# A hybrid decoder layer on eight cores: one modulation chunk ahead of the second half of x, its squares one tile later, the first tile split in two, and no masks for blocks that a core's queries cannot see

## The chip, the cores and the metric

The kernel runs on the 8 cores of one Trainium2 chip (two dies of four cores). Each core has its own engines: TensorE (PE, with PEld for its weight loads), VectorE (DVE), ScalarE (ACT), GpSimd (POOL) and SyncE (SP), which only issues transfers here. The metric is the device time of the slowest core in microseconds (us). The cores do not talk to each other: each computes 128 of the 1024 rows of the output and everything that these need.

## The reference

Cut to what matters here; all tensors are float32, S = D = 1024.

```python
mod = silu(c) @ w_ada + b_ada                 # shift1, scale1, gate1, shift2, scale2, gate2
h = rms_norm(x, norm_attn) * (1 + scale1) + shift1
q_sb, k_sb, v_sb, c_q, c_kv, k_rope = split(h @ w_in)
# group 1, "stick", 8 heads of 64: queries t see keys s < t
z = q_sb @ k_sb.T * 64 ** -0.5
log_1m = where(strict, log_sigmoid(-z), 0)
after = cumsum(log_1m, reverse=True) - log_1m
o_sb = where(strict, exp(log_sigmoid(z) + after), 0) @ v_sb
# group 2, "latent", 4 heads of 128 + 64 (the 64 turned by position): keys s <= t
q = rope(rms_norm(rms_norm(c_q) @ w_q_up));  kv = rms_norm(c_kv) @ w_kv_up
o_mla = softmax(where(causal, q @ k.T, -inf)) @ v_mla
x = x + gate1 * (concat(rms_norm(o_sb), rms_norm(o_mla)) @ w_out)
h = rms_norm(x, norm_ffn) * (1 + scale2) + shift2
return x + gate2 * ((silu(h @ w_gate) * (h @ w_up)) @ w_down)
```

## The kernel before, in words

Every product is made of three TensorE passes: each float32 operand is split into a high part (ScalarE copies it to fp32r) and a low part (VectorE subtracts), and high x high, high x low and low x high are summed in PSUM (`three`, L1436 to L1438). So each chunk of weights costs a ScalarE copy (`split`, L570 for the early weights, L580 for the late ones) and a VectorE subtraction (L927, L931).

The tokens of each core are ordered backwards from its own block of 128 rows: block 0 is its own, blocks 1 to 7 are the earlier ones as far as there are any, and the rest are blocks that its queries must not see. `past` holds 0 or -1e30 for each block.

Each engine runs its own list of instructions in the order in which it is written; semaphores join the lists. No scheduler moves anything. The stages, in TensorE's order:

1. **Modulation and keys, first half of the tokens** (`keys(0, kt)`, kt = 0 to 7). x comes transposed in 8 pieces of 512 KB (`load_x`, pieces 0 to 3 for the first 512 tokens, 4 to 7 for the rest), w_ada's first third in 8 chunks of 1 MB (`load_ada1`, four buffers, so chunk j waits for the product with chunk j - 4), w_k in two chunks of 1 MB. Chunk j gives shift and scale for channel tile j: TensorE `ada1_rows(j)` (L1471), VectorE copies the row (`ada1_row`, L965), TensorE turns it (`modulation`, L1482), VectorE adds the bias. Tile j of h is then VectorE `scaled_x` (L984), ScalarE `modulated` (L606, the high part), VectorE `h_low` (L990), and TensorE `keys(0, j)`, 12 products of 512 columns. The norm needs each token's mean square: ScalarE squares each piece of x (`squares`, L595), VectorE adds them (L946, L997, L1025), TensorE sums over channels (`token_squares`, L1453), VectorE makes the mean, GpSimd the root (L490), VectorE a diagonal (L958), TensorE spreads it (`spread_roots`, L1459). All this is woven into one loop on each engine; the squares of the second half stand between the tiles of the first. Filler products keep TensorE busy at the start (`warm`, counts in `WARM`).
2. Keys of the second half, the values (V), the queries and c_q (Q), c_kv and k_rope (E), from about 72 us to 170 us. In the middle of Q stand 16 products of one column (`modulation_columns`, L1550).
3. Attention, about 170 to 260 us. The stick heads: scores into PSUM on top of a mask (`mask`, a product of the identity with 0 or -1e30), ScalarE sigmoids, VectorE a scan, a product (L1171, L1177), turns, and the product with V. Between them lies the preparation of the latent heads: GpSimd turns k_rope (`rotary_key`, L509 to L518), GpSimd takes roots, VectorE scales queries (`latent_queries`, L1240 on). Then the latent heads' scores, again on top of a mask, softmax, and the products with the latents.
4. Output product, second norm, feed-forward: 37 chunks of 1 MB through a ring of nine buffers. SP issues each when TensorE has used the chunk nine before it (`pe_late`, L450).

The mask of a stick pair takes six products: for each of two heads the own block (128 columns, L1572), three blocks (384 columns, L1573) and four blocks (512 columns, L1575). A latent head takes three.

Of the kernel before, what the change touches and what calls it, by code (L numbers as in the profile page):

```python
# [17 lines left out]
P = 128  # L18
# [53 lines left out]
WARM = 24, 10, 4, 30, 20  # L72
# [68 lines left out]
def build(nc, io):  # L141
# [11 lines left out]
    mask_past = at("mask_past", [P, NT - 1, P], BF16, 1.75)  # L153
# [128 lines left out]
    def pair(b):  # L282
# [9 lines left out]
        pe_late silu_g t_done t_mm tT_h tT_l y_mm y_done y_out group_share dve act""".split()  # L292
# [58 lines left out]
    def _(sp):  # L351
# [43 lines left out]
        load_early(1)  # L395
        for n in range(4, 8):
            load_x(n)
        load_ada1(6)
# [68 lines left out]
    def _(pool):  # L467
# [54 lines left out]

        def key_roots(n):
            t0 = ([0] + KEY_GROUPS)[n]
            inverse_root(KN_ROW, MH * (KEY_GROUPS[n] - t0), MH * t0)
# [13 lines left out]
        def query_zeros():  # L539
# [4 lines left out]
            pool.wait_ge(sem["qr_zero"], 1)  # L544

# [17 lines left out]
    def _(act):  # L563
        A = nc.scalar.activation

# [44 lines left out]
        split(0)  # L610
        act.wait_ge(sem["mod1_add"], 1)
        for j in range(KD):
            modulated(0, j)
            if j == 2:
                split(1)
                squares(4)
                squares(5)
            elif j == 3:
                squares(6)
                squares(7)  # L620
            elif j == 6:
                roots_out()
# [296 lines left out]
    def _(dve):  # L919
        V = nc.vector  # L920
        ch = Chain(dve, sem["dve"])

        def split(i):
# [84 lines left out]
        for j in range(KD):  # L1008
# [3 lines left out]
            if j == 0:  # L1012
                h_low(0, 1)
# [4 lines left out]
            if j == 2:  # L1018
                split(1)
                add_squares(1)  # L1020
            elif j == 3:
# [4 lines left out]
            elif j == 4:  # L1026
                token_means(1)
            elif j == 5:
# [32 lines left out]
        def rotary_angles(part):  # L1061
# [117 lines left out]
        def side(what, g):  # L1179
# [18 lines left out]
            else:  # L1198
                c = slice(BANK * g, BANK * (g + 1))
                V.tensor_tensor(KRL[:, c], b, KRH[:, c], ALU.subtract).then_inc(sem["side_v"], 1)  # L1200
# [227 lines left out]
    def _(pe):  # L1428
# [17 lines left out]
        pe.wait_ge(sem["x_sq"], 3)  # L1446
        warm(WARM[0])

        def token_squares(hf):
# [4 lines left out]
            last.then_inc(sem["ssq_mm"], 1)  # L1454

# [29 lines left out]
        def keys(hf, kt):  # L1485
# [3 lines left out]
            pe.wait_ge(sem["w_l"], I_K + kt // 4 + 1)  # L1489
# [9 lines left out]
        token_squares(0)  # L1499
        warm(WARM[1], 0)  # L1500
# [4 lines left out]
        for kt in range(KD):  # L1505
# [7 lines left out]
            if kt == 4:  # L1513
                token_squares(1)
            elif kt == 5:
# [53 lines left out]
        def mask(bank, hf, kind):  # L1569

            if hf == 0:
# [465 lines left out]
```

## Time and profile before

| | |
|---|---|
| median of 3 runs | 392.24 us (392.08 to 393.0) |
| the profiled execution | 393.39 us |
| its spans | 388.0 to 391.4 us; the slowest is core 1 |
| busy on core 1 | PE 354.7 us (91%), DVE 277.1 us (71%), ACT 202.7 us (52%), POOL 41.1 us (11%) |
| moved on core 1 | 82.18 MB, 210 GB/s over the span |

A span runs from a core's first to its last instruction; the time also holds what lies around it, here 2.0 us. Core 1 is shown unless a row says otherwise. In a timeline the first number is the start in us from the core's first instruction, the second the duration; rows of equal form that follow each other are merged (x2 and so on), and the bracket says how long the engine sat idle before, and what released it. A float32 product that is not split shows as two TensorE instructions. The durations of products overlap, so the distance of two starts is what one costs.

### The profile page before, as it was taken

To read this page: it belongs to the slowest core of one execution; us is meant where nothing else is said; L and a number is where in the kernel's file an instruction comes from. 1 tells how busy PE (TensorE), PEld (TensorE's weight loads), DVE (VectorE), ACT (ScalarE), POOL (GpSimd) and SP (SyncE) were. 2 spreads that over 40 slices of the span, in tenths; PEclk is the share of its full clock that TensorE was granted. 3 is DMA by queue.
4 is the path that set the end of the run, shared out by engine and by line. 5 is a ranking of instruction groups with operands and counts; after the bars stand their busy time and mean duration, and the time that the engine had idled before them with its cause. 6 is when DMAs were issued, how large, how long until landed. Compare 5 with 4: busy or idle time off the path is not lost.

```text
span 391.4 us, 5168 instructions; the slowest of 8 cores (388.0 to 391.4 us)
## 1 busy us (share of the span) xinstructions
PE 354.7 (91%) x2053; PEld 286.1 (73%) x2053; DVE 277.1 (71%) x309; ACT 202.7 (52%) x251; POOL 41.1 (11%) x39
## 2 busy tenths in 40 slices
PE   0769689999999999999998979989969999999995
PEld 0536456888888899988665758789846888888884
DVE  0464374995996232459899975676868988898982
ACT  2330521635005132227875876776768678777850
POOL 2010001000000000010398350130000000000000
PEclk9989987999999999999999999999999999999999
DMA  6999930853837050720751063066999999999931
GB/s 178 328 335 326 340 125 0 323 182 131 303 124 281 2 158 38 248 113 17 276 214 55 0 216 110 0 199 216 301 335 351 338 345 347 350 345 346 301 148 54
DMA packets 16455, 82.18 MB, mean 210 GB/s; under 512 B 2096, under 2 KB 2224, under 8 KB 10032
## 3 DMA queue, kind: packets, MB, share of 16 engines
q1 hardware_dynamic: 16432, 81.86, 61.3%
q8 instruction: 16, 0.26, 0.3%
q14 instruction: 7, 0.06, 0.1%
HBM read 81.33 MB, written 0.52 MB: 209 GB/s over the span
## 4 chain that ended last, share of the span: by engine, by line
PE 70%; DVE 13%; DMA 6%; issue 5%; ACT 2%; POOL 2%; SPq 1%; POOLq 0%; DVEq 0%; ACTq 0%
PE ps L1436 19%; PE ps L1438 18%; PE ps L1437 18%; DMA x_in<-xT 6%; DVE left L1171 3%; PE ps L1432 3%; PE ps L1564 3%; PE ps L1444 2%; POOL rms L490 1%; PE ps L1471 1%; DVE WL L927 1%; DVE sq_sum L997 1%; DVE beta L1177 1%; PE ps L1550 1%; ACT sq L595 1%
## 5 line engine op out<-in xcount | busy, mean ns | idle before, releaser
L931 DVE TENSOR_TENSOR dL<-draw,dH 128x2048 fp32r<-128x2048 f32 x36 | 81.0, 2288 | 10.3 <-ACT dH L580 10.3
L580 ACT ACTIVATE dH<-draw 128x2048 fp32r<-128x2048 f32 x36 | 67.3, 1916 | 3.5 <-DMA draw<-down 2.8
L1436 PE MATMUL ps<-WH,hH 128*128 128x512 f32 (+1 forms) x128 | 45.0, 352 | 0.5 <-DVE low L1133 0.5
L1438 PE MATMUL ps<-WH,hL 128*128 128x512 f32 (+1 forms) x128 | 44.7, 349 | 0.0
L1437 PE MATMUL ps<-WL,hH 128*128 128x512 f32 (+1 forms) x128 | 44.7, 349 | 0.0
L490 POOL TENSOR_TENSOR rms<-ms,nhalf 128x1 f32<-128x1 f32 (+3 forms) x12 | 16.6, 1388 | 217.0 <-DVE ms L939 209.1
L1436 PE MATMUL ps<-dH,h2H 128*128 128x512 f32 x88 | 35.8, 407 | 1.5 <-DVE h2L L1395 1.5
L1438 PE MATMUL ps<-dH,h2L 128*128 128x512 f32 x88 | 34.5, 392 | 0.0
L1437 PE MATMUL ps<-dL,h2H 128*128 128x512 f32 x88 | 34.3, 390 | 0.0
L927 DVE TENSOR_TENSOR WL<-raw,WH 128x2048 fp32r<-128x2048 f32 (+4 forms) x14 | 25.8, 1841 | 11.5 <-ACT WH L570 11.4
L1436 PE MATMUL ps<-hH,WH 128*128 128x512 f32 x64 | 27.3, 426 | 3.5 <-DVE hL L990 3.5
L570 ACT ACTIVATE WH<-raw 128x2048 fp32r<-128x2048 f32 (+4 forms) x14 | 21.3, 1528 | 17.2 <-DMA raw<-w_k 10.8
L1436 PEld LDWEIGHTS ps<-WH,hH 128*128 128x128 f32 x128 | 24.0, 188 | 3.3 <-DVE low L1133 0.8
L1438 PE MATMUL ps<-hH,WL 128*128 128x512 f32 x64 | 26.3, 411 | 0.0
L1437 PE MATMUL ps<-hL,WH 128*128 128x512 f32 x64 | 26.1, 408 | 0.0
L1437 PEld LDWEIGHTS ps<-WL,hH 128*128 128x128 f32 x128 | 24.0, 188 | 2.5
L1438 PEld LDWEIGHTS ps<-WH,hL 128*128 128x128 f32 x128 | 24.0, 188 | 2.5
L606 ACT ACTIVATE hH<-x_in,mod 128x512 fp32r<-128x512 f32 x16 | 11.4, 721 | 26.2 <-DVE x_in L984 26.2
L1171 DVE TENSOR_TENSOR_SCAN left<-omb 128x1023 f32<-128x1023 f32 x8 | 19.8, 2480 | 4.4 <-ACT omb L670 4.4
L1436 PEld LDWEIGHTS ps<-dH,h2H 128*128 128x128 f32 x88 | 16.5, 188 | 5.4 <-DVE dL L931 1.3
L1436 PEld LDWEIGHTS ps<-hH,WH 128*128 128x128 f32 x64 | 12.8, 199 | 8.9 <-DVE hL L990 4.4
L1438 PEld LDWEIGHTS ps<-dH,h2L 128*128 128x128 f32 x88 | 16.5, 188 | 3.7
(268 smaller groups left out, 756.5 us busy)
## 6 DMA issues: line engine op xcount, KB each, us to landing
draw<-gu SPq DMA_DIRECT2D x22, 1024.0 KB, 10.6
draw<-down SPq DMA_DIRECT2D x11, 1024.0 KB, 12.6
ada<-ada SPq DMA_DIRECT2D x8, 1024.0 KB, 16.8
ada<-ada SPq DMA_DIRECT2D x16, 512.0 KB, 4.9
gate_w<-ada_g SPq DMA_DIRECT2D x16, 512.0 KB, 6.8
x_in<-xT SPq DMA_DIRECT2D x8, 512.0 KB, 11.1
draw<-wout SPq DMA_DIRECT2D x4, 1024.0 KB, 5.7
raw<-w_q SPq DMA_DIRECT2D x4, 896.0 KB, 7.2
```

What stands on the lines that cost most here:

```text
L490: G.tensor_tensor(rms[:, row, at0:at0 + n], ms[:, row, at0:at0 + n], nhalf[:, 0:n], ALU.pow).then_inc(sem["pow_done"], 1)
L570: A(WH[s][:, 0:width(i)], raw[s][:, 0:width(i)], ACT.Copy).then_inc(sem["w_h"], 1)
L580: A(late_high(j)[:], draw[j % NR][:], ACT.Copy).then_inc(sem["d_h"], 1)
L606: A(hH[:, hf, j, :], x_in[:, j, c], ACT.Identity, bias=mod1[:, j:j + 1]).then_inc(sem["hH_done"], 1)
L927: V.tensor_tensor(WL[s][:, 0:width(i)], raw[s][:, 0:width(i)], WH[s][:, 0:width(i)], ALU.subtract).then_inc(sem["w_l"], 1)
L931: V.tensor_tensor(dL[j % NR][:], draw[j % NR][:], late_high(j)[:], ALU.subtract).then_inc(sem["d_l"], 1)
L1171: V.tensor_tensor_scan(l[:, 1:S], x[:, 0:S - 1], x[:, 0:S - 1], 1.0, ALU.mult, ALU.bypass).then_inc(sem["s_scan"], 1)
L1432: return nc.tensor.transpose(out, src, ident[:])
L1436: mm(out, lhs[0], rhs[0], start=first, stop=False, skip_group_check=shared)
L1437: mm(out, lhs[0], rhs[1], start=False, stop=False, skip_group_check=shared)
L1438: return mm(out, lhs[1], rhs[0], start=False, stop=last, skip_group_check=shared)
L1564: last = mm(ps[:, b, 0:c.stop - c.start], l, w[:, kt % 2, c], start=(kt == 0 and k == 0), stop=(kt == KD - 1 and k == 2))
```

## The change

It has four parts.

- **SP's queue.** Modulation chunk 6 is issued ahead of pieces 4 to 7 of x instead of behind them.
- **The weave of the first stage.** On ScalarE the squares of pieces 4 and 5 move from behind the split of w_k's second chunk to behind the high part of tile 3, those of 6 and 7 from behind tile 3 to behind tile 4, and the copy of the spread roots to behind tile 7. VectorE's adds, mean and diagonal and TensorE's `token_squares(1)` and `spread_roots(1)` move back by one tile in the same way.
- **The first tile.** Filler is cut from 24 and 10 products to 15, 6 and 5; `token_squares(0)` stands ahead of the first modulation product; mean and diagonal stand ahead of the modulation on VectorE; the split of w_k's first chunk is made in two halves, of which `keys(0, 0)` and `keys(0, 1)` need the first.
- **Masks.** Only the own block is masked by a product. For the stick heads the values of blocks out of reach are multiplied by 0 as V leaves PSUM (`valid`). For the latent heads the otherwise unused row 64 of KRL holds 0 or -1e30 for each key (written by GpSimd) and the same row of QR2 holds 1, so that the product L1731, which is there anyway, adds the mask.

```diff
-WARM = 24, 10, 4, 30, 20
+WARM = 15, 6, 5, 30, 20
@@ SP
         load_early(1)
+        load_ada1(6)
         for n in range(4, 8):
             load_x(n)
-        load_ada1(6)
         load_ada1(7)
@@ GpSimd, rotary_key, after the last of its steps
+            pool.wait_ge(sem["masks"], 1)
+            row, one = [x.unsqueeze(2).broadcast_to([P - ROPE, NT, P]) for x in (past[ROPE:P, :], ones[ROPE:P, 0:NT])]
+            G.tensor_tensor(KRL[ROPE:P, :].rearrange("p (t n) -> p t n", t=NT), row, one, ALU.mult).then_inc(sem["kr_done"], 1)
+            pool.wait_ge(sem["kr_done"], 3)
@@ GpSimd, query_zeros
+            G.memset(QR2[ROPE:ROPE + 1, :, :].bitcast(F32), 1.0).then_inc(sem["qr_zero"], 1)
+            pool.wait_ge(sem["qr_zero"], 2)
@@ ScalarE
+        def split_first_rows():
+            act.wait_ge(*early_fill(0))
+            A(WH[0][:, 0:2 * BANK], raw[0][:, 0:2 * BANK], ACT.Copy).then_inc(sem["first_h"], 1)
+            A(WH[0][:, 2 * BANK:4 * BANK], raw[0][:, 2 * BANK:4 * BANK], ACT.Copy).then_inc(sem["w_h"], 1)
...
-        split(0)
+        split_first_rows()
...
             if j == 2:
                 split(1)
+            elif j == 3:
                 squares(4)
                 squares(5)
-            elif j == 3:
+            elif j == 4:
                 squares(6)
                 squares(7)
-            elif j == 6:
+            elif j == 7:
                 roots_out()
...
-            A(VS[:, m, :], ps[:, m, :], ACT.Copy).then_inc(sem["v_odd"], 1)
+            act.wait_ge(sem["masks"], 1)
+            A(VS[:, m, :], ps[:, m, :], ACT.Copy, scale=valid[:, m:m + 1]).then_inc(sem["v_odd"], 1)
@@ VectorE
+        token_means(0)
         ada1_row(0)
+        roots_diagonal(0)
+        split_first_rows(0)
         modulation(0)
-        token_means(0)
-        roots_diagonal(0)
-        split(0)
...
-                V.tensor_copy(mask_past[:], past[:, 1:NT].unsqueeze(2).broadcast_to([P, NT - 1, P])).then_inc(sem["masks"], 1)
+                V.tensor_scalar(valid[:], past[:], 0.0, None, ALU.is_ge).then_inc(sem["masks"], 1)
...
-            V.tensor_copy(VS[:, m, :], ps[:, m, :]).then_inc(sem["v_even"], 1)
+            dve.wait_ge(sem["masks"], 1)
+            V.tensor_scalar(VS[:, m, :], ps[:, m, :], valid[:, m:m + 1], None, ALU.mult).then_inc(sem["v_even"], 1)
@@ TensorE
-        ada1_rows(0)
+        warm(WARM[0])
         token_squares(0)
         warm(WARM[1], 0)
+        ada1_rows(0)
+        warm(WARM[2], 0)
         modulation(0)
         spread_roots(0)
...
-            if kt == 4:
+            if kt == 5:
                 token_squares(1)
-            elif kt == 5:
+            elif kt == 6:
                 spread_roots(1)
...
-                mask(b + hf, hf, M_CAUSAL)
-                three(out, (QNH[:, h, :], QNL[:, h, :]), (KNH[:, h, c], KNL[:, h, c]), False, False, shared=True)
+                if hf == 0:
+                    mask_own_block(b, M_CAUSAL)
+                three(out, (QNH[:, h, :], QNL[:, h, :]), (KNH[:, h, c], KNL[:, h, c]), hf == 1, False, shared=True)
```

On ScalarE, from the split of w_k's first chunk (`WH_89`) to the copy of the spread roots (`bc`), before; `hH` is the high part of a tile, `sq_sum` and `sq` are squares of pieces 4 to 7:

```order
L570 ACTIVATE WH_89<-raw_77 128x2048
L606 ACTIVATE hH<-x_in,mod_63 128x512 x3
L570 ACTIVATE WH_90<-raw_78 128x2048
L595 ACTIVATE sq_sum<-x_in 128x1024
L595 ACTIVATE sq_103<-x_in 128x1024
L606 ACTIVATE hH<-x_in,mod_63 128x512
L595 ACTIVATE sq_102<-x_in 128x1024
L595 ACTIVATE sq_103<-x_in 128x1024
L606 ACTIVATE hH<-x_in,mod_63 128x512 x3
L600 ACTIVATE bc<-ps 128x512
```

The same stretch of the change:

```order
L576 ACTIVATE WH_89<-raw_77 128x1024
L577 ACTIVATE WH_89<-raw_77 128x1024
L619 ACTIVATE hH<-x_in,mod_63 128x512 x3
L583 ACTIVATE WH_90<-raw_78 128x2048
L619 ACTIVATE hH<-x_in,mod_63 128x512
L608 ACTIVATE sq_sum<-x_in 128x1024
L608 ACTIVATE sq_103<-x_in 128x1024
L619 ACTIVATE hH<-x_in,mod_63 128x512
L608 ACTIVATE sq_102<-x_in 128x1024
L608 ACTIVATE sq_103<-x_in 128x1024
L619 ACTIVATE hH<-x_in,mod_63 128x512 x3
L613 ACTIVATE bc<-ps 128x512
```

The fourth `hH`, tile 3, now stands ahead of the first pair of squares, and the fifth ahead of the second pair; the copy to `bc` has one tile more ahead of it.

On TensorE, the first stick pair's mask and scores before:

```order
L1572 MATMUL ps<-mask_own,identb 128x128
L1573 MATMUL ps<-mask_past,identb 128x384
L1575 MATMUL ps<-mask_past,identb 128x512
L1572 MATMUL ps<-mask_own,identb 128x128
L1573 MATMUL ps<-mask_past,identb 128x384
L1575 MATMUL ps<-mask_past,identb 128x512
L1592 MATMUL ps<-KH,QPH 128x512 x2
```

And in the change:

```order
L1599 MATMUL ps<-mask_own,identb 128x128 x2
L1615 MATMUL ps<-KH,QPH 128x512 x2
L1615 MATMUL ps<-KL,QPH 128x512 x2
L1615 MATMUL ps<-KH,QPL 128x512 x2
L1615 MATMUL ps<-KH,QPH 128x512 x2
```

Four of six mask products are gone, here and in three more stick pairs; each of the four latent heads loses two of three.

## Rows read from the trace of the kernel before

**Rows 1.** Chain that ended last, by engine, from the page.
```profile
PE 70%; DVE 13%; DMA 6%; issue 5%; ACT 2%; POOL 2%; SPq 1%; POOLq 0%; DVEq 0%; ACTq 0%
```

**Rows 2.** Spans and mean granted TensorE clock of two cores.
```profile
core 1: 391.4 us, clock 0.983
...
core 5: 390.6 us, clock 0.978
```

**Rows 3.** Timeline of TensorE, core 1, first stage and the first product of V.
```profile
27.50 0.50 PE L1436 MATMUL ps<-hH,WH 128*128 128x512 f32 x1
...
45.86 0.50 PE L1436 MATMUL ps<-hH,WH 128*128 128x512 f32 x1 [3.55 <-DVE hL L990]
...
56.59 0.58 PE L1482 MATMUL ps<-per_group,ada_row 128*128 128x1 f32 x4 [1.31 <-DVE ada_row L965]
...
61.32 0.63 PE L1438 MATMUL ps<-hH,WL 128*128 128x512 f32 x1
61.74 0.63 PE L1436 MATMUL ps<-hH,WH 128*128 128x512 f32 x1
...
93.52 0.39 PE L1436 MATMUL ps<-WH,hH 128*128 128x512 f32 x1
93.75 0.39 PE L1437 MATMUL ps<-WL,hH 128*128 128x512 f32 x1
```

**Rows 4.** Timeline of ScalarE, core 1, first stage.
```profile
39.79 1.91 ACT L570 ACTIVATE WH<-raw 128x2048 fp32r<-128x2048 f32 x1 [5.05 <-DMA raw<-w_k]
...
43.36 1.06 ACT L595 ACTIVATE sq<-x_in 128x1024 f32<-128x1024 f32 x1 [0.42 <-DMA x_in<-xT]
...
49.24 1.06 ACT L595 ACTIVATE sq<-x_in 128x1024 f32<-128x1024 f32 x1 [2.99 <-DVE sq_sum L997]
```

**Rows 5.** Timeline of VectorE, core 1, first stage.
```profile
45.06 0.75 DVE L990 SCALAR_TENSOR_TENSOR hL<-x_in,mod,hH 128x512 fp32r<-128x512 f32 x1 [6.46 <-ACT hH L606]
...
51.72 2.55 DVE L997 TENSOR_TENSOR sq_sum<-sq_sum,sq 128x1024 f32<-128x1024 f32 x2
54.30 0.69 DVE L1025 TENSOR_TENSOR sq_sum<-sq_sum 128x512 f32<-128x512 f32 x1
```

**Rows 6.** Modulation chunks: all issues of L363, and time to landing of the last.
```profile
L363 SPq DMA_DIRECT2D ada<-ada x8: 328/614/4127, 5.9 to 35.8; - x8
...
ada<-ada SPq DMA_DIRECT2D x2, 1024.0 KB, 17.9
```

**Rows 7.** Busy times from 27.5 to 45.9 us, core 1; last columns DMA share, GB/s.
```profile
27.50:45.90 18.40, 14.21 (x114) 9.95 (x113) 6.64 (x16) 6.80 (x7) 0.00 (x0) 1.00 1.01 333
```

**Rows 8.** First product of V in TensorE's timeline, core 0.
```profile
89.11 0.39 PE L1436 MATMUL ps<-WH,hH 128*128 128x512 f32 x1
```

**Rows 9.** Busy times from 140 to 150 us, core 5; PEclk stands third from the end.
```profile
140.00:150.00 10.00, 10.00 (x51) 9.44 (x50) 2.10 (x4) 1.54 (x2) 0.00 (x0) 0.66 0.39 122
```

**Rows 10.** Chain that ended last, in order of time, second half of the first stick mask.
```profile
170.20 0.16 PE ps L1573
170.36 0.22 PE ps L1575
```

**Rows 11.** Timeline of VectorE, core 1, attention.
```profile
192.25 0.17 DVE L1154 TENSOR_SCALAR ms<-ssx 128x4 f32<-128x4 f32 x1 [1.24 <-ACT junk L690]
...
215.04 1.40 DVE L1240 SCALAR_TENSOR_TENSOR qtok<-qtok,rms,rows 128x192 f32<-128x192 f32 x4
```

**Rows 12.** Timeline of TensorE, core 1, last turn of the softmax weights.
```profile
257.89 1.06 PE L1432 MATMUL ps<-ident,pm 128*128 128x128 f32 x8 [1.59 <-DVE pTL L1262]
```

**Rows 13.** Timeline of GpSimd, core 1, attention.
```profile
201.02 3.14 POOL L514 TENSOR_TENSOR krc<-krn,trig 128x512 f32<-128x512 f32 x1
...
213.84 3.89 POOL L490 TENSOR_TENSOR rms<-ms,nhalf 128x4 f32<-128x4 f32 x2 [1.73 <-DVE ms L939]
218.22 0.52 POOL L543 MEMSET QR<- 64x512 f32 x1 [0.49 <-DVE qrot L1248]
228.75 1.64 POOL L490 TENSOR_TENSOR rms<-ms,nhalf 128x8 f32<-128x8 f32 x1 [10.01 <-DVE ms L939]
230.47 1.90 POOL L533 TENSOR_TENSOR kn<-kn,rms 128x1024 f32<-128x1024 f32 x1
```

**Rows 14.** Timeline of ScalarE, core 1: V's copies, and a copy with a scale column.
```profile
134.52 0.60 ACT L649 ACTIVATE VS<-ps 128x512 f32<-128x512 f32 x1 [0.76 <-PE ps L1438]
...
207.38 0.72 ACT L705 ACTIVATE ckTH<-ps,cols 128x512 fp32r<-128x512 f32 x1
```

**Rows 15.** Timeline of ScalarE, core 1, one of the last chunks of weights.
```profile
374.60 1.92 ACT L580 ACTIVATE dH<-draw 128x2048 fp32r<-128x2048 f32 x1 [1.44 <-DMA draw<-down]
```

More of the change, by code:

```diff
@@ L152, in build @@
     mask_own = at("mask_own", [P, 2, P], BF16, 1.25)
-    mask_past = at("mask_past", [P, NT - 1, P], BF16, 1.75)
+    valid = at("valid", [P, NT], F32, 1.75)
     cq = at("cq", [P, QR], F32, 3.5)
@@ L291, in build @@
         m_max m_exp m_tr p_h p_l ctx_mm ctx_h ctx_l up_mm om_done om_sq mix_mm mix_h mix_l out_mm x2_done x2_sq diag2_done h2_mm h2_h h2_f h2_l d_h d_l
-        pe_late silu_g t_done t_mm tT_h tT_l y_mm y_done y_out group_share dve act""".split()
+        first_h first_l pe_late silu_g t_done t_mm tT_h tT_l y_mm y_done y_out group_share dve act""".split()
     sem = {n: ctx.enter_context(nc.semaphore(n)) for n in names}
@@ L921, in _, with split_first_rows @@
         ch = Chain(dve, sem["dve"])
+        def split_first_rows(part):
+            c = slice(2 * BANK * part, 2 * BANK * (part + 1))
+            dve.wait_ge(sem["w_h"] if part else sem["first_h"], 1)
+            V.tensor_tensor(WL[0][:, c], raw[0][:, c], WH[0][:, c], ALU.subtract).then_inc(sem["w_l"] if part else sem["first_l"], 1)
         def split(i):
@@ L1012, in _ @@
             if j == 0:
+                split_first_rows(1)
                 h_low(0, 1)
@@ L1019, in _ @@
                 split(1)
+            elif j == 3:
                 add_squares(1)
-            elif j == 3:
+            elif j == 4:
                 add_squares(2)
@@ L1199, in side @@
                 c = slice(BANK * g, BANK * (g + 1))
-                V.tensor_tensor(KRL[:, c], b, KRH[:, c], ALU.subtract).then_inc(sem["side_v"], 1)
+                V.tensor_tensor(KRL[0:ROPE, c], b[0:ROPE], KRH[0:ROPE, c], ALU.subtract).then_inc(sem["side_v"], 1)
         def key_sums(g):
@@ L1454, in token_squares @@
             last.then_inc(sem["ssq_mm"], 1)
+        pe.wait_ge(sem["x_sq"], 3)
+        warm(WARM[0])
+        token_squares(0)
+        warm(WARM[1], 0)
         def spread_roots(hf):
@@ L1488, in keys @@
             pe.wait_ge(sem["hL_done"], KD * hf + kt + 1)
-            pe.wait_ge(sem["w_l"], I_K + kt // 4 + 1)
+            if kt < 2:
+                pe.wait_ge(sem["first_l"], 1)
+            else:
+                pe.wait_ge(sem["w_l"], I_K + kt // 4 + 1)
             w = hl(I_K + kt // 4, (4, 512))
@@ L1498, in _ @@
         ada1_rows(0)
-        token_squares(0)
-        warm(WARM[1], 0)
+        warm(WARM[2], 0)
         modulation(0)
@@ L1567, in _, with mask_own_block @@
         last.then_inc(sem["q_mm"], 1)
-        def mask(bank, hf, kind):
-            if hf == 0:
-                mm(ps[:, bank, 0:P], identb[:], mask_own[:, kind, :], start=True, stop=False, skip_group_check=True)
-                mm(ps[:, bank, P:BANK], identb[:], mask_past[:, 0:3, :].rearrange("p t n -> p (t n)"), start=False, stop=False, skip_group_check=True)
-            else:
-                mm(ps[:, bank, :], identb[:], mask_past[:, 3:7, :].rearrange("p t n -> p (t n)"), start=True, stop=False, skip_group_check=True)
+        def mask_own_block(bank, kind):
+            mm(ps[:, bank, 0:P], identb[:], mask_own[:, kind, :], start=True, stop=False, skip_group_check=True)
         def stick_scores(i):
@@ L1584, in stick_scores @@
             for e in range(2):
-                for hf in range(2):
-                    mask(2 * e + hf, hf, M_STRICT)
+                mask_own_block(2 * e, M_STRICT)
             for hf in range(2):
@@ L1591, in stick_scores @@
                         o = slice(SBD * e, SBD * (e + 1))
-                        last = mm(ps[:, 2 * e + hf, :], q[o, i, :], k[o, i, c], start=False, stop=(n == 2), skip_group_check=True)
+                        last = mm(ps[:, 2 * e + hf, :], q[o, i, :], k[o, i, c], start=(hf == 1 and n == 0), stop=(n == 2), skip_group_check=True)
             last.then_inc(sem["s_qk"], 1)
@@ L1721, in scores @@
                 pe.wait_ge(sem["act"], 3)
+                pe.wait_ge(sem["qr_zero"], 2)
+                pe.wait_ge(sem["kr_done"], 3)
             elif h >= 2:
```

6 lines of the change are left out of this document (2 added, 4 removed).

## The prediction, written before the change was run

> **What bounds the kernel now.** I read the chain that ended last first: TensorE holds 70% of it [rows 1], so what counts is what TensorE waits for or issues in vain. Then the cores: a metric that is the slowest of eight needs to know whether one core is slow for a reason of its own. Core 1 has 391.4 us and core 5 has 390.6 [rows 2], but they lose their time in different places. The first product of V, which ends the stage that this change rearranges, starts at 93.52 on core 1 [rows 3] and at 89.11 on core 0 [rows 8]. Core 1's own timeline shows why: in the sixth tile, `keys(0, 5)`, two products stand 0.42 apart, where those of V stand 0.23 apart [rows 3], so TensorE ran there at its lower level, 1.2 GHz. Core 5 loses later: from 140 to 150 us its granted clock is 0.66 although TensorE is busy all the time [rows 9]. At half speed in two thirds of those 10 us it loses about 3.4 us of work. The slowest core is thus either one with a half-speed stretch in the first stage or one with it near `modulation_columns`.
>
> In the first stage TensorE follows other engines. `keys(0, 3)` starts at 45.86 after 3.55 idle, released by VectorE's low part [rows 3]. VectorE had itself been idle 6.46, for ScalarE's high part [rows 5]. ScalarE had the split of w_k's second chunk from 39.79 to 41.70, then the squares, the second of which ends at 44.42 [rows 4]. Transfers are the other limit: from 27.5 to 45.9 us they move 333 GB/s at a share of 1.01 [rows 7]. The end of the program follows TensorE as well: a late weight chunk is awaited for only 1.44 us [rows 15], and late chunks are issued at TensorE's pace, so what is gained ahead of them moves them too.
>
> The profiled execution took 393.39 us, core 1's span and 2.0 around it; the median of the three is 1.15 below it. My sum goes by the execution, and then the 1.15 comes off.
>
> **The change, part by part.**
>
> *Queue and weave, core 1.* The high part of tile 3 now follows the split: it starts at 41.7 and takes about 0.65 (44.42 to 45.06, [rows 4, 5]); VectorE's low part takes 0.75 [rows 5]. `keys(0, 3)` then starts at about 43.2 instead of 45.86. Next late are the squares. One chunk of 1 MB now goes ahead of x, which is 3.15 us at 333 GB/s [rows 7], so the square that started at 43.36 [rows 4] starts at about 46.5 and ends at 47.6. The high part of tile 4 stands behind it: 48.25, low part 49.0, and `keys(0, 4)` runs its twelve products of 0.23 until 51.8. Queued behind the squares on ScalarE are the high parts, and TensorE waits for these.
>
> `keys(0, 5)` stands behind the product with the last modulation chunk. That chunk was issued at 35.8 and landed 17.9 later [rows 6], at 53.7; it stays the last transfer of this set, so I leave it there. With about 1.0 for the product `keys(0, 5)` starts at 54.7. Before, its fourth product stood at 61.74 [rows 3], so at 0.42 each it began near 60.4. VectorE's adds (2.55 and 0.69, [rows 5]) come behind the last squares; these need the first add, which is late with them, so all are done near 56.1 instead of 54.99. The turn of the modulation follows the adds by 1.6, as now (54.99 to 56.59, [rows 3, 5]); that gives 57.7, then `token_squares(1)` and at 59.2 `keys(0, 6)`, to 62.0. In its shade run mean and root; diagonal, spread and low part make the last tile start at about 63.9 by my estimate, so it ends at 66.6. Before, it ended 96 products of 0.23 ahead of V, at 71.4 [rows 3]. Gain on core 1: 4.8 us, of which nearly 3 is the half-speed stretch that I take not to come back there.
>
> On core 0 the same subtraction gives 67.0 for the end before [rows 8]. Its walk has the same last transfer and ends at 65.5 to 66.6; I take a gain of 1.6 us for the cores without the half-speed stretch. Bounds: 0, if the later squares take back what tile 3 gains, and 3, if TensorE meets no wait behind chunk 7.
>
> *First tile.* Fewer fillers, the mean ahead of the modulation and the split in halves bring `keys(0, 0)` from 27.50 [rows 3] to 25.3 to 26.0. I count nothing: tiles 0 to 2 are done sooner, and then tile 3 waits for w_k's second chunk, whose split already waits 5.05 us on the transfer [rows 4]. That wait is the cover. If the fillers' loss brings half speed, the same wait swallows about 2.3 us of it. SP now waits for the third modulation product before it issues x's second half; the queue has work until w_k lands, so this costs nothing here, and 1 us at most.
>
> *Masks.* In a stick score two halves lose 0.16 and 0.22 each [rows 10], 0.76 per pair. For pairs 0 and 1 this lies on TensorE's path until VectorE waits for ScalarE's squares behind it at 192.25; that wait is only 1.24 [rows 11], so of 1.52 some 1.25 arrives. Pairs 2 and 3 are scored while VectorE sets the pace and give nothing. Each latent head loses about 0.39, four heads 1.55, where TensorE is dense; the last turn waits 1.59 on VectorE [rows 12], which follows the scores, so it comes some 1.6 sooner. Sum 2.9; bounds 0.8 (latent heads alone, half of it swallowed by that wait) and 3.2.
>
> *What the masks cost elsewhere.* GpSimd writes 64x1024 into KRL, an operation of which the trace has no row. It starts when GpSimd comes free at 212.1, ahead of the roots at 213.84, which have 1.73 idle before them. The near row is 128x1024 in 1.90; the far one 128x512 in 3.14, beside VectorE's scans and products [rows 13], so 6.3 for its length. I take 1.9 to 2.3, by the row of the same length: the roots move by 0.2 to 0.5 and with them VectorE's queries at 215.04 [rows 11]; cost 0.3. At 6.3 it would cost some 4 us, the upper bound; the lower is 0.
>
> The Trainium skill (SBUF — State Buffer, "SBUF: two separate sides") says that VectorE and GpSimd share a port pair that one instruction holds to its end, against VectorE's operations with two SBUF inputs. The two rows of GpSimd agree: the slow one lies beside such products, the fast one does not. By that rule the write runs at the near row's speed as long as VectorE is at reductions there, and it would meet the two-input queries only if it came late.
>
> The memset of QR2's row stands ahead of 10.01 idle [rows 13]: nothing. V's copies take a scale column: 0.72 for 0.60 [rows 14], in the shade of TensorE's 0.76 lead; uncovered it would be eight times 0.12, 1 us. VectorE's `valid` replaces a larger cast where it has slack: nothing.
>
> **The sum.** Cores that lose near 140 us: 390.6 less 1.6, less 2.9, plus 0.3 is 386.4. Core 1: 391.4 − 4.8 − 2.6 = 384.0, and with the second stretch, which any core can draw, 387.4. The slowest of eight: 386.5. With 2.0 around it that is 388.5 for an execution like the profiled one, and 387.3 for the median. I predict 387.2 us.
>
> **The rivals.** By 0.3%, about 1.2 us, a measurement tells this kernel from no change.
>
> 1. *The half-speed stretch of the first stage stays or moves.* TensorE still waits ahead of tiles 4 and 5, on ScalarE and on chunk 7. Core 1 then keeps about 2 to 3 us: 389.5. For it: two of the idle stretches remain. Against: core 0 crosses the same stage without it [rows 8].
> 2. *The masks are hidden*: the wait at 192.25 and that at 257.89 swallow them; only 1.6 us is left: 390.6. Against it speaks that both waits end on work that follows TensorE's scores [rows 11, 12].
> 3. *GpSimd is slow.* The write takes 6.3, the roots come 4 us late, and VectorE's queries and all latent scores with them: 387.2 + 4 = 391.2, no change.
> 4. *Slower.* With 14 fillers fewer and the waits moved, TensorE runs at 1.2 GHz for most of the first stage. A tile's twelve products then cost 12 × 0.2 = 2.4 more. It decides from (5 + 1.2) / 2.4, about 2.6 tiles beyond those of today: 394 to 396. Against: the waits for transfers swallow the first tile's share.
> 5. *No core draws a half-speed stretch, early or late*: 384.
>
> **How the numbers follow.** The forecast, 385.5 to 388.8, has 0.58; rival 1 0.17; rival 2 0.08; rival 3 0.05; rival 4 0.05; rival 5 0.07. Faster: the forecast, rivals 1 and 5, and most of 2, 0.88. Same: rival 3 and the rest of 2, 0.07. Slower: 0.05. The range takes rivals 1 and 2 in and leaves 3, 4 and the far end of 5 out: 384.0 to 391.0.
>
> **What would show it.** `keys(0, 3)` starts near 43.2 on core 1, the squares of piece 5 near 46.5, `keys(0, 5)` near 54.7 behind chunk 7, V at 88 to 89 on every core. In attention, VectorE's wait at 192.25 shrinks or ends sooner by about 1.2 than the stage moved; GpSimd's write takes about 2 us and the roots keep their distance; the last turn comes 1.6 sooner against the scores of the first latent head. The granted clock from 57 to 64 and from 140 to 150 us tells which core is slowest. The forecast is wrong if the time between V's start and the last turn does not shrink by 2.5 us, or if V's start spreads over the cores by more than 2 us.

## The result and the profile after

| | before | the change |
|---|---|---|
| median, same chip | 392.16 us | 388.65 us (4 runs) |
| ratio | | 0.990 (95% interval 0.9873 to 0.9926) |
| profiled execution | 393.39 us | 388.79 us |
| its slowest core | core 1, 391.4 us | core 2, 387.0 us |

The ratio leaves out a disturbed run of the change, which the median holds; the ratio times 392.16 is 388.2 us. The forecast was 387.2 for the median and 388.5 for an execution like the profiled one.

The chain that ended last still has 70% on TensorE, as in [rows 1]. Spans and clocks of the cores after, which answer to [rows 2]:

```profile
core 1: 384.1 us, clock 0.990
core 2: 387.0 us, clock 0.982
```

So the slowest core is another one. To see why, I cut each core's time at five starts in TensorE's timeline: the first product of V, the first stick score, the first latent score, the last turn and the last product. Median of the eight cores, with the range:

| stretch, us | before | after |
|---|---|---|
| start to V | 89.4 (88.5 to 93.5) | 87.2 (86.1 to 87.8) |
| V to first stick score | 78.5 (77.0 to 80.1) | 77.8 (77.8 to 79.4) |
| first stick to first latent score | 70.4 (70.3 to 70.5) | 70.6 (70.0 to 70.9) |
| first latent score to last turn | 17.0 | 15.7 |
| last turn to the last product | 129.2 | 129.2 |

On core 1 the first stick score and the first latent score start here before (the last turn is in [rows 12]):

```profile
170.51 0.49 PE L1592 MATMUL ps<-KH,QPH 64*128 64x512 f32 x2
...
240.86 0.53 PE L1436 MATMUL ps<-KNH,QNH 128*128 128x512 f32 x1
```

And these two and the last turn in the change:

```profile
163.82 0.50 PE L1615 MATMUL ps<-KH,QPH 64*128 64x512 f32 x2
...
234.46 0.48 PE L1460 MATMUL ps<-KNH,QNH 128*128 128x512 f32 x1
...
250.15 1.06 PE L1456 MATMUL ps<-ident,pm 128*128 128x128 f32 x8 [1.59 <-DVE pTL L1286]
```

The gain is there in the first stage (2.2 us on the median core, 7.5 on core 1), ahead of the first stick score (0.75) and in the latent heads (1.35). Between stick and latent scores, where four mask products per pair are gone as well, nothing arrived on the median core, and 0.3 us on three cores. Behind the last turn nothing changed: the whole rest moved.

TensorE's timeline of the change, core 1, first stage (starts, durations and idle as in [rows 3]):

```profile
41.27 0.50 PE L1460 MATMUL ps<-hH,WH 128*128 128x512 f32 x1
...
50.29 1.07 PE L1497 MATMUL ps<-ada,silu_c 128*32 128x256 f32 x16 [0.41 <-DMA ada<-ada]
51.29 0.50 PE L1460 MATMUL ps<-hH,WH 128*128 128x512 f32 x1
...
59.76 1.12 PE L1485 MATMUL ps<-diag,ones 128*128 128x512 f32 x2 [0.69 <-DVE diag L979]
60.33 0.80 PE L1460 MATMUL ps<-hH,WH 128*128 128x512 f32 x1
...
64.20 0.47 PE L1460 MATMUL ps<-hH,WH 128*128 128x512 f32 x1 [0.56 <-DVE hL L1011]
...
86.06 0.39 PE L1460 MATMUL ps<-WH,hH 128*128 128x512 f32 x1
```

`keys(0, 3)` starts at 41.27 instead of 45.86, `keys(0, 5)` at 51.29, right behind the product with the last modulation chunk, as forecast, and V at 86.06 instead of 93.52. But two new waits stand at the end: `keys(0, 7)` (60.33) follows the spread of the roots, which waits 0.69 for VectorE's diagonal, and the first tile of the second half (64.20) starts 3.87 behind `keys(0, 7)`, where its twelve products take 2.75. Before, `keys(0, 7)` and the tile behind it stood 2.72 apart (69.04 and 71.76).

ScalarE's timeline of the change, core 1, the stretch of [rows 4]:

```profile
37.91 1.92 ACT L583 ACTIVATE WH<-raw 128x2048 fp32r<-128x2048 f32 x1 [4.25 <-DMA raw<-w_k]
39.73 0.70 ACT L619 ACTIVATE hH<-x_in,mod 128x512 fp32r<-128x512 f32 x1
42.25 1.06 ACT L608 ACTIVATE sq_sum<-x_in 128x1024 f32<-128x1024 f32 x1 [1.82 <-DMA x_in<-xT]
43.70 1.06 ACT L608 ACTIVATE sq<-x_in 128x1024 f32<-128x1024 f32 x1 [0.39 <-DMA x_in<-xT]
```

The high part now follows the split, and the squares wait for x. Both transfers came earlier than I had put them: w_k's second chunk by 1.9 us, and piece 5 at 43.7, not 46.5.

VectorE, GpSimd and ScalarE of the change, core 1, which answer to [rows 11, 13, 14]. VectorE in the attention first:

```profile
184.82 0.17 DVE L1178 TENSOR_SCALAR ms<-ssx 128x4 f32<-128x4 f32 x1 [0.48 <-ACT junk L705]
...
206.09 0.67 DVE L960 TENSOR_SCALAR ms<-ssx 128x4 f32<-128x4 f32 x1
...
207.38 0.17 DVE L960 TENSOR_SCALAR ms<-ssx 128x16 f32<-128x16 f32 x1
...
208.13 1.40 DVE L1264 SCALAR_TENSOR_TENSOR qtok<-qtok,rms,rows 128x192 f32<-128x192 f32 x4
```

GpSimd, the same stretch:

```profile
203.97 0.74 POOL L518 TENSOR_TENSOR krr<-krc,krs 128x256 f32<-128x256 f32 x1
204.84 1.89 POOL L525 TENSOR_TENSOR KRL<-past,ones 64x1024 fp32r<-64x1024 f32 x1
206.90 3.88 POOL L490 TENSOR_TENSOR rms<-ms,nhalf 128x4 f32<-128x4 f32 x2 [0.17 <-DVE ms L960]
```

The write into KRL took 1.89, and the roots, which had 1.73 idle ahead of them before, now start 0.17 behind it. VectorE's means of four columns, 0.17 long at 184.82, took 0.67 and ended at 206.76, with the write (206.73). ScalarE's copies of V with their scale column, the second of four:

```profile
127.06 0.69 ACT L664 ACTIVATE VS<-ps,valid 128x512 f32<-128x512 f32 x1 [0.67 <-PE ps L1462]
```

Busy times of the change from 140 to 150 us and from 227 to 230 us on core 1 (columns: window, its length, busy time and instructions of PE, PEld, DVE, ACT and POOL, then TensorE's granted clock, DMA share, GB/s):

```profile
140.00:150.00 10.00, 10.00 (x56) 9.49 (x56) 2.46 (x5) 2.37 (x4) 0.55 (x1) 0.83 0.10 39
...
227.00:230.00 3.00, 3.00 (x19) 3.00 (x18) 1.82 (x2) 1.32 (x2) 0.05 (x1) 0.60 0.00 0
```

And from 140 to 150 us on core 2, the slowest, which answers to [rows 9]:

```profile
140.00:150.00 10.00, 10.00 (x48) 9.42 (x48) 2.04 (x4) 2.20 (x4) 0.00 (x0) 0.66 0.23 72
```

At the end of the block of one-column products or right behind it, TensorE fell to 1.2 GHz for a while on all eight cores. Core 1 lost 1.6 us there, where it had lost nothing before, and cores 2 and 4 lost 3.2. That makes core 2 the slowest. Ahead of the latent scores (227 to 230 us) core 1 fell to the lower level as well, and the stretch from first stick to first latent score is 0.55 to 0.85 us longer on five cores than on the other three.

### The profile page after: what moved, and what is told of

The parts are those of the page before. It is cut to its first block, busy times and chain, and to the rows that moved or that the text cites. A ratio compares the mean times of both kernels' runs of the same rounds, so it can differ in the third digit from the quotient of the medians.

```text
span 387.0 us, 5118 instructions; the slowest of 8 cores (383.7 to 387.0 us)
## 1 busy us (share of the span) xinstructions
PE 352.0 (91%) x2021; PEld 287.1 (74%) x2021; DVE 277.2 (72%) x310; ACT 203.3 (53%) x252; POOL 43.6 (11%) x41
## 4 chain that ended last, share of the span: by engine, by line
PE 70%; DVE 12%; DMA 6%; issue 5%; ACT 3%; SPq 2%; POOLq 0%; POOL 0%; DVEq 0%; ACTq 0%
PE ps L1460 19%; PE ps L1462 18%; PE ps L1461 18%; DMA ada<-ada 4%; PE ps L1456 4%; DVE left L1195 3%; PE ps L1592 3%; DMA x_in<-xT 2%; PE ps L1468 1%; SPq L357 1%; PE ps L1578 1%; PE ps L1497 1%; DVE beta L1201 1%; PE ps L1615 1%; PE ps L1474 1%
## 5 line engine op out<-in xcount | busy, mean ns | idle before, releaser
L948 DVE TENSOR_TENSOR WL<-raw,WH 128x1792 fp32r<-128x1792 f32 (+4 forms) x13 | 23.5, 1808 | 12.2 <-ACT WH L583 12.1
L583 ACT ACTIVATE WH<-raw 128x1792 fp32r<-128x1792 f32 (+4 forms) x13 | 19.4, 1498 | 11.4 <-DMA raw<-w_e 4.5
L1461 PEld LDWEIGHTS ps<-dL,h2H 128*128 128x128 f32 x88 | 16.6, 188 | 3.4 <-issue 0.2
```

What stands on the lines that cost most here:

```text
L583: A(WH[s][:, 0:width(i)], raw[s][:, 0:width(i)], ACT.Copy).then_inc(sem["w_h"], 1)
L948: V.tensor_tensor(WL[s][:, 0:width(i)], raw[s][:, 0:width(i)], WH[s][:, 0:width(i)], ALU.subtract).then_inc(sem["w_l"], 1)
L1461: mm(out, lhs[0], rhs[1], start=False, stop=False, skip_group_check=shared)
```

## The experiments

They ran on three chips, on each of which the kernel before takes about 394 us: the four parts on one, the next four runs on another, the last three on a third. First stages run 1 to 1.5 us later there than in the profiles above (V at 90.5 instead of 89.4 where the stage is that of before). So first stages are compared among runs of one chip, and each ratio is to the kernel before on the same chip. What belongs to each part is as the change's description has it.

**Masks alone.** Only the masks part:

```diff
 (queue, weave and first tile as before)
-mask(...)                     # six products per stick pair, three per latent head
+mask_own_block(...)           # two and one; valid, KRL's and QR2's rows as in the change
```

> Only the masks part of the change; queue, weave and first tile stay as before. Theory from the two traces: the path loses 0.75 us ahead of the first stick score and 1.35 us in the latent heads; the second pair's 0.75 is given back 0.5 by GpSimd's write into KRL (VectorE's means end with it and the roots start 0.5 later) and the rest, or more, by a half-speed stretch of TensorE between the stick and the latent stage. That gives 1.6 to 2.1 us less than before, a ratio of 0.995 to 0.996. Rival, the prediction's sum: 2.9 less 0.3, 2.6 us, ratio 0.9934.

Measured: 0.9962 (0.9942 to 0.9981), 1.5 us less. V to the first stick score takes 77.75, 0.76 less than before at the same clock level; first stick to first latent score 70.8 (before 70.4), with 70.6 to 70.9 on seven cores and 70.04 on one; the latent heads 15.68 instead of 17.03. That is 1.7 us by stages. The prediction's 2.6 us, a ratio of 0.9934, lies outside the interval: its sum for the masks was too large. The expected 1.6 to 2.1 us holds by the stages and is just missed by the time.

**The stage alone, the first tile alone, the weave alone.** Three runs that split the rest:

```diff
 stage_alone:  masks as before
 first_alone:  masks, SP's queue and the weave as before
 weave_alone:  masks, WARM, token_means(0) ... split_first_rows as before
```

> Queue, weave and first tile as in the change, masks as before. Theory: the first product of V starts at 86 to 88 us on every core, as in the change, and the slowest core gains what it lost before by its half-speed stretch, less what a longer such stretch near the modulation columns may cost: 2 to 2.8 us, ratio 0.993 to 0.995. Rival: the stage gains only 1.6 us, what the prediction gave the cores without such a stretch, ratio 0.996.

> Only the first tile's part: fewer fillers, the split in halves, mean and diagonal earlier. The prediction counted nothing for it, since the wait for w_k's second chunk swallows it: V starts where it started before and the ratio is 1.000, 0.998 to 1.002. Rival: the part moves the modulation chunks' issues forward and takes TensorE's half-speed stretch of tile 0 away, so that keys(0, 3) starts up to 1.5 us sooner and V up to 1.5 us: ratio 0.996.

> Only the queue's and the weave's part, masks and first tile as before. The prediction's theory: this part alone carries the first stage's gain, so V starts as soon as with all of the stage (86 to 88 us) and the ratio is that of the stage alone, 0.993 to 0.995. Rival: half of the stage's gain comes from the first tile, and V starts 1 us or more later than in the run with both: ratio 0.997.

Measured: stage 0.9962 (0.9941 to 0.9984), weave 0.9958 (0.9943 to 0.9972), first tile 1.0048 (1.003 to 1.0066). V's start, median of the cores: 90.5 in the masks run, whose first stage is that of before, 88.6 with the stage, 89.0 with the weave, 92.2 with the first tile.

So the weave carries the stage's gain, as the prediction had it. The gain is smaller than I expected, 0.993 to 0.995: the stage's value fits its rival's 0.996, the weave's lies between 0.995 and its rival's 0.997, and the intervals leave both open. V starts 0.4 us later with the weave than with the whole stage, where that rival asked for 1.

Both expectations on the first tile fell: alone it makes the kernel 1.9 us slower. The windows show a part of how. From 42 to 46 and from 46 to 50 us, core 7, with the first tile alone:

```profile
42.00:46.00 4.00, 0.00 (x0) 0.00 (x0) 0.00 (x0) 3.50 (x5) 0.00 (x0) 0.75 1.06 354
46.00:50.00 4.00, 3.12 (x7) 2.48 (x8) 3.92 (x3) 0.99 (x2) 0.00 (x0) 0.50 1.02 354
```

The same core and windows in the masks run, whose first stage is that of before:

```profile
42.00:46.00 4.00, 2.97 (x28) 2.00 (x26) 0.00 (x0) 2.81 (x5) 0.00 (x0) 1.00 1.04 351
46.00:50.00 4.00, 3.04 (x12) 2.17 (x12) 3.90 (x3) 1.01 (x2) 0.00 (x0) 1.00 1.02 348
```

And with the weave alone:

```profile
42.00:46.00 4.00, 3.87 (x30) 2.76 (x30) 3.26 (x5) 0.98 (x2) 0.00 (x0) 1.00 1.00 301
46.00:50.00 4.00, 2.36 (x24) 1.26 (x24) 2.15 (x4) 3.36 (x4) 0.00 (x0) 1.00 1.04 351
```

`keys(0, 3)` starts at the same time in the first two (46.88 and 46.91): it waits for w_k's second chunk and the work behind it. With tiles 0 to 2 done sooner TensorE only waits longer for it, 6.53 us instead of 1.93, and comes out of the wait at 1.2 GHz. With the weave the wait is short and the clock stays.

But this fall is not where most of the 1.9 us goes. On core 7 itself V starts only 0.3 us later than in the masks run (91.82 and 91.53), since other waits follow. From `keys(0, 3)` to `keys(0, 7)` the masks run takes 20.0 to 20.1 us on seven cores; with the first tile alone it is 20.5 on three cores and 21.6 to 23.6 on five. The 0.4 comes with a pause of VectorE that stands on all eight cores of this run and on none of the masks run; core 2:

```profile
54.31 0.75 DVE L996 SCALAR_TENSOR_TENSOR x_in<-x_in,a,ps 128x512 f32<-128x512 f32 x1 [0.52 <-DVE a L984]
```

The five slower cores run at half speed later in the stage, between 52 and 68 us. Core 2 with the first tile alone, then in the masks run:

```profile
56.00:60.00 4.00, 4.00 (x27) 2.71 (x27) 1.89 (x6) 0.68 (x1) 1.02 (x1) 0.50 0.00 0
```

```profile
56.00:60.00 4.00, 4.00 (x35) 3.13 (x36) 2.73 (x7) 0.91 (x2) 1.02 (x1) 1.00 0.00 0
```

Whether the longer wait brings on this later fall, and where VectorE's pause comes from, no run shows.

**The mask rows by ScalarE.** GpSimd's write into KRL goes to ScalarE, which sits idle there:

```diff
-G.tensor_tensor(KRL[ROPE:P, :]..., row, one, ALU.mult).then_inc(sem["kr_done"], 1)
+        side("ckT", 3)
+        act.wait_ge(sem["kr_done"], 2)
+        act.wait_ge(sem["masks"], 1)
+        A(KRL[ROPE:P, :]..., past[ROPE:P, :]..., ACT.Copy).then_inc(sem["kr_done"], 1)
```

> The whole change, but ScalarE writes the mask rows of KRL (one copy of 64x1024, about 1.1 us, where it sits idle 1.9 us) instead of GpSimd. Theory: GpSimd's write cost 0.5 us twice over, once because the roots of the query norm queue behind it, once because VectorE's 4-column operation ahead of them is held to its end (0.66 instead of 0.17 us); without it that operation takes 0.17 again, and from the first stick score to the first latent score it takes 69.5 to 69.6 us on cores whose clock does not fall there and 70.1 to 70.4 on the others, 0.5 less than in the change; ratio to the kernel before 0.986 to 0.989. Rival: the lost time there is the half-speed stretch alone; the stretch from first stick to first latent score stays at 70.0 to 70.9, and so does the ratio of the change, 0.990.

Measured: 0.9876 (0.9854 to 0.9899), in the expected range; the interval overlaps the change's, so time alone does not tell the two apart. The stages tell it: from first stick to first latent score five cores take 69.53 to 69.59 and three 70.36 to 70.38, where the change has 70.04 to 70.09 and 70.63 to 70.88. The faster group is 0.5 lower, the slower one 0.3 to 0.5. ScalarE's timeline in this run, core 0, has the write:

```profile
207.15 1.05 ACT L839 ACTIVATE KRL<-past 64x1024 fp32r<-64x1024 f32 x1
```

And VectorE's, core 1, the means ahead of the roots:

```profile
210.44 0.17 DVE L958 TENSOR_SCALAR ms<-ssx 128x4 f32<-128x4 f32 x1
```

These means are 0.17 long again. One thing in the expectation was wrong: the cost does not arise twice. The roots stand behind the write on GpSimd, which ends at 206.73 in the change, and VectorE's stretched operation ends with it; without the stretch the roots would still have waited for the write, by the order of GpSimd's list. The 0.5 is the write's end against the means' end.

**The norm's chain moved up.**

```diff
-            if kt + 2 < KD:
-                modulation(kt + 2)
             if kt == 5:
                 token_squares(1)
+            if kt + 2 < KD:
+                modulation(kt + 2)
@@ VectorE: roots_diagonal(1) ahead of h_low(0, 7) instead of behind it
```

> The whole change, with two steps of the second half's norm moved up: TensorE's sum of squares ahead of the turn of the last modulation chunk, VectorE's diagonal ahead of the low part of tile 7. Theory: the change made the norm's chain end behind tile 7, so that the first tile of the second half waits 1.1 us for it (3.9 us from keys(0, 7) to keys(1, 0), where twelve products take 2.75) and keys(0, 7) itself waits 0.7 for the diagonal. Moved up, keys(1, 0) starts 3.0 to 3.4 us behind keys(0, 7) and V 1.0 to 1.7 us sooner than in the change; ratio 0.986 to 0.988. Rival: the chain follows the last squares anyway, and nothing moves: 0.990.

Measured: 0.9867 (0.9843 to 0.9892), on two runs. The value is below the change's, but the intervals overlap. The stretch is read from the combination below, which has the same edit: `keys(0, 6)` to `keys(0, 7)` takes 3.33 us on the four cores that keep their clock, 4.24 in the change on core 1, and `keys(0, 7)` to the next tile still 3.84. The wait for the diagonal is gone there, 0.9 us. On the other four cores the clock falls (granted 0.50 from 60 to 62 us on core 5), and the same distance takes 4.8 to 4.9; in the change only core 0 has that (4.87). The wait behind `keys(0, 7)` stayed, since that tile starts as soon as the roots are spread, and copy, scaling, high and low part of the next tile take longer than its products. So the expected 1.0 to 1.7 was too large by the second wait and by that fall: V's start, median of the cores, is 88.4 in the combination and 88.8 and 88.6 in the two other runs on this chip that have the change's first stage.

**The columns spread.**

```diff
-            if kt == KD - 2:
-                modulation_columns()           # its waits, then 16 products of one column in a row
+            if kt == KD - 3:
+                modulation_columns()           # the waits alone, one tile earlier
...
+                    if kt >= KD - 3 and not (kt == KD - 1 and k == 2):
+                        modulation_column(6 * (kt - KD + 3) + 2 * k + b)
```

> The whole change, with the 16 one-column products that stand in one block of 4.4 us between the wide products of the queries spread one by one between the last 16 of these. Theory: TensorE's clock falls right behind that block on every core, for 1.6 us of loss or for 3.2, and the slowest core is one that draws 3.2; spread, the products do not pull the clock down, V to the first stick score takes 76.2 us on every core instead of 77.8 to 79.4, and the ratio is 0.983 to 0.986. Rival: the clock falls all the same, or the spread products wait for VectorE's sums, which are now needed one tile earlier: 77.8 or more, ratio 0.990 or above.

Measured: 0.985 (0.9829 to 0.9871), in the expected range. V to the first stick score takes 76.18 or 76.19 on all eight cores. TensorE's timeline in the change, core 2, around the block (each one-column product shows as two):

```profile
138.26 0.57 PE L1592 MATMUL ps<-WH,hL 128*128 128x512 f32 x2
138.67 4.41 PE L1578 MATMUL ps<-ones,acc 128*128 128x1 f32 x32
142.94 1.09 PE L1592 MATMUL ps<-WH,hH 128*128 128x512 f32 x2
```

A pair of wide products takes 0.41 from start to start ahead of the block and 0.75 to 0.9 behind it. And the same place with the columns spread, core 1:

```profile
139.01 0.48 PE L1594 MATMUL ps<-WH,hL 128*128 128x512 f32 x1
139.33 0.28 PE L1579 MATMUL ps<-ones,acc 128*128 128x1 f32 x2
139.47 0.42 PE L1594 MATMUL ps<-WH,hL 128*128 128x384 f32 x1
139.73 0.28 PE L1579 MATMUL ps<-ones,acc 128*128 128x1 f32 x2
```

Its window from 140 to 150 us has the full clock:

```profile
140.00:150.00 10.00, 10.00 (x70) 9.74 (x70) 2.97 (x6) 2.37 (x4) 0.55 (x1) 1.00 0.22 61
```

So the block of one-column products, during which TensorE is never idle, is what brings the lower clock. It does not bring it every time: in the eight profiles with the block that I cut by stages, 54 of 64 cores lose 1.6 or 3.2 us in this stretch and ten lose nothing, while of the 24 cores in the three kernels with the columns spread none loses any. What decides in the block's case stays open, and the edit also starts the products one tile earlier, which was not tried alone.

**The three together.**

```diff
+ the edits of the three runs above in one kernel
```

> The three edits of the runs beside it together. If each acts on its own stretch, their gains add: 0.5 and 1.0 to 1.7 and 1.6 to 3.2 us less than the change, ratio to the kernel before 0.977 to 0.983. Rival: the weights' transfers, which follow TensorE's pace, or the half-speed stretch ahead of the latent scores take half of it back: 0.984 to 0.987.

Measured: 0.9807 (0.9787 to 0.9827), 7.6 us less than the kernel before and in the expected range. Against the change's 0.990 the three runs gain 0.0107 together and the combination 0.0093: the gains add within the noise, though the change itself did not run on this chip. This is the lowest ratio of all runs, and its interval lies below the change's.

**The change again, and the change without the first tile.**

```diff
 change_again: the change
 no_first:     the change with WARM, token_means(0) ... split_first_rows as before
```

> The change itself once more, beside the two runs that are compared with it. From the parts measured alone (stage 0.9962, masks 0.9962): 0.990 to 0.9925. If the parts hindered each other it would be above 0.994.

> The change without the first tile's part (queue, weave and masks stay). Theory: the first tile's sooner work only fills a wait that the weave leaves; alone it lengthened TensorE's wait ahead of keys(0, 3) and brought the lower clock to six cores, but with the weave it is worth 0 to 0.4 us, so the ratio is that of the change within 0.001 and V starts at most 0.5 us later. Rival: the first tile's part harms the change too, as it harmed the kernel before by 0.0048, and without it the ratio is 0.986 to 0.988.

Measured: the change 0.9916 (0.9887 to 0.9945), without the first tile 0.989 (0.9863 to 0.9917). The parts add up (0.9962 times 0.9962 is 0.9924). Whether the first tile helps or harms the change is not resolved: the intervals overlap, and the two values lie further apart than the expected 0.001, towards the rival.

**The combination with fillers.**

```diff
         stick_turn(6)
+        evacuated("kv", 7)
+        warm(10)
         evacuated("krT", 0)
...
         stick_turn(7)
+        warm(6)
```

> The combination of the three edits (mask rows by ScalarE, the norm's chain moved up, the columns spread), and 16 filler products of 256 columns in TensorE's two waits ahead of the first latent turn. Theory: the time of 0.8 us that some cores lose between first stick and first latent score (70.4 instead of 69.6) is TensorE's lower clock behind these waits; with the waits filled the clock holds, the stretch takes 69.5 to 69.7 on all eight cores, and the ratio is 0.978 to 0.980. Rival: the clock falls behind other waits of that stretch (ahead of the turns at about 205 us), or the fillers delay the turns behind them: 70.0 to 70.8 on some cores and 0.9805 or more.

Measured: from first stick to first latent score 69.53 to 69.59 on all eight cores; in the combination three had 70.35 to 70.39. Busy times in the combination, core 1, from 224 to 227 and 227 to 230 us:

```profile
224.00:227.00 3.00, 1.20 (x9) 0.96 (x10) 1.59 (x3) 3.00 (x5) 2.97 (x2) 0.99 1.02 249
227.00:230.00 3.00, 3.00 (x15) 3.00 (x16) 1.82 (x2) 0.91 (x3) 0.52 (x1) 0.50 0.33 120
```

And with the fillers:

```profile
224.00:227.00 3.00, 1.68 (x15) 1.51 (x15) 2.02 (x4) 2.99 (x5) 2.92 (x2) 1.00 1.17 243
227.00:230.00 3.00, 2.56 (x24) 2.14 (x21) 1.81 (x2) 2.17 (x4) 1.67 (x2) 1.00 0.70 240
```

The lower clock behind these waits is thus what costs 0.8 us on the cores that draw it. That the fillers hold it off rests on this one profile: the run with the columns spread has no such fillers, and only one of its cores has the longer stretch (70.84, the others 70.02 to 70.06). The ratio, 0.9819 (0.9784 to 0.9853), above the expected 0.978 to 0.980, rests on two runs and does not separate this kernel from the combination; there the slowest core is set by the first stage (V at 89.8 on core 1, at 87.0 on core 3).

## Why the prediction was right, and where its steps were not

**The time.** 388.65 lies in the range, and the profiled 388.79 is near the 388.5 of the sum; the forecast of 387.2 is at the lower end of the ratio's interval. That agreement is in part luck, since errors in both directions cancel. V starts at 86.1 to 87.8, sooner than the 88 to 89 that the prediction gave for every core. And one of its own signs of being wrong came: the time from V's start to the last turn should shrink by 2.5 us, and on the median core it went from 165.9 to 164.1, by 1.8. So the first stage gave more than forecast, and what follows it less. (The other sign stayed away: V's start spreads by 1.8 us, under 2.)

**First stage: right mechanism, sizes off.** The weave takes the squares out of the way, the next limit is the last modulation chunk, and the half-speed stretch of core 1 did not come back; core 2, which has the latest V (87.84), has a short one (granted 0.51 from 54 to 56 us). Core 1 gained 7.5 us instead of 4.8, the median core 2.2 instead of 1.6. A step that failed is the landing of the last chunk at 53.7: its product, which waited for it, started at 50.29. And the square that waits for piece 5 started at 43.70 instead of 43.36 [rows 4], not 3.15 later: in this execution w_k's second chunk, ahead of it, had landed 1.9 us sooner, so by my estimate the chunk of 1 MB cost about 2.2. The new wait of 1.1 us behind `keys(0, 7)` was not in the walk: it ended with "so it ends at 66.6" and let the second half follow at once, though the copy of the roots had been moved behind tile 7 too.

**First tile, "I count nothing".** In the change this holds as far as the runs resolve. The step's reason was half of it: the wait for w_k does swallow the time, as `keys(0, 3)` starts no sooner with the part alone. But the part alone costs 1.9 us, and neither the longer wait nor the fall behind it explains that: 0.4 of it comes with a pause of VectorE, and most of the rest with a later half-speed stretch on five cores, whose cause stays open. Half speed in the first stage is rival 4's mechanism; in the change it is too short to decide, with stretches on cores 0, 2 and 6 behind 40 us.

**Masks, 2.9.** Mis-sized (and its terms, 1.25 and 1.55, add up to 2.8): 0.76 ahead of the first stick score as worked out, 1.35 instead of 1.55 in the latent heads, but of the second pair only 0.3 stayed, and on three cores alone. VectorE did get its 0.75 (its wait shrank from 1.24 to 0.48, [rows 11]), but 0.5 went to GpSimd's write, and a clock fall ahead of the latent scores took 0.55 to 0.85 more on the other five cores. That fall was in no rival. The runs show it as a fall behind TensorE's waits. It comes with the masks' part: the masks run has the longer stretch on seven of eight cores, the four kernels that keep all mask products on three of 32. Which of the part's edits brings it was not tried by itself; without GpSimd's write three cores of eight still have it.

**GpSimd's write, 1.9 to 2.3 and 0.3.** It took 1.89, the row of the same length, and cost 0.5, the upper end of "0.2 to 0.5".

What I drew from the Trainium skill (SBUF — State Buffer, "SBUF: two separate sides") I read too narrowly. I looked for VectorE operations with two SBUF inputs; the section names operations in a 2-port mode beside them, and the operation that was held to the write's end has one input in SBUF (0.67 us against 0.17 with ScalarE as the writer). The write started first (204.84) and the means ended with it, as the section has it for an operation in such a mode; no row shows the mode. The trace agrees only in part: beside the roots, which GpSimd runs from 206.90, VectorE's means of 16 columns took 0.17 (207.38).

**Scaled copies of V.** ScalarE's took 0.69 and VectorE's 0.75 in the change, and no product behind them started later than the stage did: nothing, as forecast.

**Which core is slowest.** The prediction took 386.5 for it, from cores that lose near 140 us, and core 2 has 387.0 by that stretch. "Which any core can draw" was right in kind: in this profile of the change each core draws it. Why cores 1 and 7 did not before stays open; their later start is not enough of a reason, as cores whose V starts no later than the median go without it in other runs (core 1 with the stage alone, core 2 in the change without the first tile).

## What to carry to other kernels

Work that is brought forward to a wait only lengthens the wait, and here the kernel even became slower with it (ratio 1.0048): shorten the wait first. When steps of a chain move back by a tile, follow the chain to its last user, since the end of it can stick out behind the last tile. And try products of one column between wide ones instead of in a block: here that was worth 1.6 to 3.2 us. A total that comes out right proves little for its terms; the prediction's own signs, stage by stage, told more.

## What the hardware showed that I had not expected

- TensorE was never idle in the 4.41 us of 16 one-column products, and yet its granted clock fell at their end or right behind them on all cores of the change, for a loss of 1.6 or 3.2 us; with the same products spread it stayed at full speed on all eight.
- VectorE's operation on 128x4 elements went from 0.17 to 0.67 us beside GpSimd's write of 64x1024, and back to 0.17 when ScalarE did the write; the same operation on 128x16 took 0.17 beside GpSimd's roots.
- In the change, the masks run, the run with ScalarE's mask rows and the change without the first tile, each core's V to the first stick score took 76.2, 77.8 or 79.4 us: the loss at that block came in steps of 1.6 us.
